# Norms by token tile, and the first chunk behind each norm with the tokens stationary

## The edit

Each norm is done tile by tile: squares, root, scaling, turn, parts and split of tile 0, then of tile 1. ACT makes the parts of even slices and DVE those of odd ones, into `nb2`; ACT copies four slices at a time to the high part, DVE subtracts. In each feed-forward the first gate and up chunks are loaded as two blocks, each of 4 feature slices of both, and computed by `rows_pass` with the tokens stationary and 512 weight columns moving; the result is copied to `rows0` by ACT and turned back by PE (`first_turn`). In the second input projection the column order changes: the chunk `fv` at 1024 comes first and is computed by tile halves. The turn of tile 0 stands ahead of the last product of the stage before it in norms 1, 2, 4 and 5; in norm 3 it stands after the last gate product, and the sigmoids of the two tiles stand apart, with table loads between them.

```diff
-            def row_hi(m, gain, shift):
-                for k in range(KT):
-                    act.wait_ge(sem("h_turned"), 4 * (m - 1) + k // 2 + 1)
-                    a_.activation(hh[:, k, :], h_of[m][:, k, :], ACT.Identity, bias=shift(k), scale=gain(k)).then_inc(sem("hhi_ready"), 1)
+            def row_part(m, t, k, gain, shift):
+                act.wait_ge(sem("h_turned"), 2 * (m - 1) + t + 1)
+                a_.activation(nb2[:, k, tile_of(t)], h_of(m, k, t), ACT.Identity, bias=shift(k), scale=gain(k)).then_inc(sem("part_act"), 1)
+            def row_hi(m, t, c):
...
+                a_.copy(hh[:, 4 * c:4 * c + 4, tile_of(t)], nb2[:, 4 * c:4 * c + 4, tile_of(t)]).then_inc(sem("hhi_ready"), 1)
+            def rows_hi(m, t, gain, shift):
...
+                for c in range(2):
+                    for k in (4 * c, 4 * c + 2):
+                        row_part(m, t, k, gain, shift)
+                    row_hi(m, t, c)
...
-            for n in range(3):
+            for n in range(2):
                 gate_sig(n)
-                if n:
-                    row_square(3, 0, n - 1)
-                    gain_square(0, n - 1)
-            hi(PGATE + 5)
-            gate_sig(3)
+            hi(PGATE + 4)
             a_.preload_act_table_set("natural_log_exp_and_others")
-            row_square(3, 1, 0)
-            gain_square(1, 0)
+            for n in range(2):
+                row_square(3, 0, n)
+                gain_square(0, n)
             gain_bias(0)
             gain_root(0)
-            row_square(3, 1, 1)
+            a_.preload_act_table_set("sigmoid_and_others")
+            for n in range(2, 4):
+                gate_sig(n)
+            a_.preload_act_table_set("natural_log_exp_and_others")
+            hi(PGATE + 5)
+            rows_hi(3, 0, lambda k: gain2[:, k:k + 1], lambda k: modT[:, k:k + 1])
+            for n in range(2):
+                row_square(3, 1, n)
+                gain_square(1, n)
             gain_bias(1)
-            gain_square(1, 1)
             gain_root(1)
-            row_hi(3, lambda k: gain2[:, k:k + 1], lambda k: modT[:, k:k + 1])
+            rows_hi(3, 1, lambda k: gain2[:, k:k + 1], lambda k: modT[:, k:k + 1])
...
             x_update(X_OUT2, 1, psA[:, 1, :], (sem("out_rows"), 4), 2)
+            row_scale(5, 0)
             x_update(X_OUT2, 2, psA[:, 2, :], (sem("wt_used"), OUT2 + 3), 2)
-            row_scale(5, 0)
+            row_parts(5, 0, lambda k: gain2[:, 16 + k:17 + k], lambda k: modT[:, 48 + k:49 + k])
+            row_lo(5, 0, 0)
             x_update(X_OUT2, 3, psA[:, 3, :], (sem("wt_used"), OUT2 + 4), 2)
+            row_lo(5, 0, 1)
+            lo(OUT2 + 5)
             row_scale(5, 1)
-            lo(OUT2 + 5)
-            row_lo(5, lambda k: gain2[:, 16 + k:17 + k], lambda k: modT[:, 48 + k:49 + k])
+            row_parts(5, 1, lambda k: gain2[:, 16 + k:17 + k], lambda k: modT[:, 48 + k:49 + k])
+            row_lo(5, 1, 0)
+            row_lo(5, 1, 1)
...
+            def rows_pass(b, bank, half, t, m):
+                have_hi(b)
+                pe.wait_ge(sem("hhi_ready"), h_at(m, t, half) + 1)
+                pe.wait_ge(sem("hlo_ready"), h_at(m, t, half) + 1)
+                wh, wl = (kview(x[b % 3], 4) for x in (whi, wlo))
+                for k in range(4):
+                    kk = 4 * half + k
+                    pe.matmul(bank, hh[:, kk, tile_of(t)], wh[:, k, :], start=(kk == 0), stop=False, skip_group_check=True)
+                    pe.matmul(bank, hl[:, kk, tile_of(t)], wh[:, k, :], start=False, stop=False, skip_group_check=True)
                 have(b)
+                for k in range(4):
+                    kk = 4 * half + k
+                    ins = pe.matmul(bank, hh[:, kk, tile_of(t)], wl[:, k, :], start=False, stop=(kk == KT - 1), skip_group_check=True)
+                return ins
...
             def ffn(b, f, m):
-                gemm_pair(b, [FIRST[f][0][:, FIRST[f][1 + n], :] for n in range(2)], m)
+                bank, turned = FIRST[f][0], FIRST[f][1]
...
+                rows_pass(b, bank[:, 0, :], 0, 0, m)
+                row_turn(m, 1)
+                rows_pass(b + 1, bank[:, 0, :], 1, 0, m).then_inc(sem("first_rows"), 1)
+                for n in range(2):
+                    rows_pass(b + n, bank[:, 1, :], n, 1, m).then_inc(sem("wt_used"), 1)
+                first_turn(0)
+                first_turn(1)
...
-            gemm_pair(IN2, [in2_bank(0), in2_bank(1)], 4)
-            head_mean(0)
-            for j in range(2, FOX):
+            pe.wait_ge(sem("hlo_ready"), h_at(4, 0, 1) + 1)
+            tok_half(IN2, in2_bank(0)[:, 0:S], 0)
+            row_turn(4, 1)
+            pe.wait_ge(sem("hlo_ready"), h_at(4, 1, 1) + 1)
+            tok_half(IN2, in2_bank(0)[:, S:2 * S], 1).then_inc(sem("wt_used"), 1)
+            for j in range(1, FOX):
```

More of the change, by code:

```diff
@@ L410, in ada, with pair @@
                 sp.dma_start(kview(adar[r], 2), adaw[:, k0:k0 + 2, c0:c0 + D]).then_inc(sem(f"ada{r}_loaded"), 16)
+            def pair(b, w1, w3, half):
+                return [(kview(raw[b % 3], 4)[:, :, 256 * n:256 * n + 256], w.rearrange("(k p) n -> p k n", p=P)[:, 4 * half:4 * half + 4, 0:256])
+                        for n, w in enumerate((w1, w3))]
             def ffn(b, f, w1, w3, w2):
-                load(b, cols(b, w1, 0))
-                load(b + 1, cols(b + 1, w3, 0))
+                for n in range(2):
+                    load(b + n, pair(b + n, w1, w3, n))
                 if f == 0:
@@ L470, in raw_count @@
                         if b >= IN2 + MISC_AT[m] and (b - IN2 - MISC_AT[m]) % 3 == 0)
+            extra += sum(1 for first in (FFN1, FFN2, FFN3) for n in (first, first + 1) if n <= b and n % 3 == b % 3)
             return 16 * (b // 3 + 1 + extra) + 16 * i
@@ L523, in gain_square @@
                 act.wait_ge(sem("xg_ready"), 2 * t + c + 1)
-                a_.activation(nbr2[:, t, side(c)], nbr[:, t, side(c)], ACT.Square,
+                a_.activation(f_s[:, c, :], nbr[:, t, side(c)], ACT.Square,
                               accum_out=st(sg_at + 2 * t + c)).then_inc(sem("gain_square"), 1)
@@ L531, in gain_bias @@
                 act.wait_ge(sem("gain_square"), 2 * t + 1)
[L532 to L535, removed]
+                a_.activation(st(gv_at + t), st(sg_at + 2 * t), ACT.Identity, bias=zero, scale=1.0 / D).then_inc(sem("gain_step"), 1)
@@ L537, in gain_root @@
+                a_.activation(st(ru_at + t), st(sq_at + 2 * t + 1), ACT.Identity, bias=st(rb_at + t), scale=1.0 / D).then_inc(sem("gain_step"), 1)
+                act.wait_ge(sem("gain_step"), 4 * t + 2)
+                a_.activation(st(gb_at + t), st(ru_at + t), ACT.Identity, bias=st(gv_at + t), scale=EPS).then_inc(sem("gain_step"), 1)
             def gain_root(t):
                 act.wait_ge(sem("gain_square"), 2 * t + 2)
-                act.wait_ge(sem("gain_bias"), t + 1)
-                a_.activation(st(gl_at + t), st(sg_at + 2 * t + 1), ACT.Ln, bias=st(gb_at + t), scale=1.0 / D).then_inc(sem("gain_log"), 1)
@@ L559, in _ @@
                 act.wait_ge(sem(f"x{t}_loaded"), 16)
[L560 to L563, removed]
+                a_.activation(xn[:, t, :], xr[:, t, :], ACT.Square, accum_out=row_sq[:, t:t + 1]).then_inc(sem("row_step"), 1)
+                act.wait_ge(sem("row_step"), 2 * t + 1)
+                a_.activation(row_ln[:, t:t + 1], row_sq[:, t:t + 1], ACT.Ln, bias=eps, scale=1.0 / D).then_inc(sem("row_step"), 1)
+                act.wait_ge(sem("row_step"), 2 * t + 2)
                 a_.activation(row_rs[:, t:t + 1], row_ln[:, t:t + 1], ACT.Exp, scale=-0.5).then_inc(sem("row_rs"), 1)
@@ L778, in step @@
                     hidden_hi(i + 1)
-                hi(b + 2)
+                for t in range(TT):
+                    act.wait_ge(*((sem("first_rows"), f + 1) if t == 0 else (sem("wt_used"), b + 2)))
+                    a_.copy(rows0[:, t, :], FIRST[f][0][:, t, :]).then_inc(sem("rows0_ready"), 1)
+                    if t == 0:
+                        hi(b + 2)
+                hi(b + 3)
                 if f:
                     act.wait_ge(sem("actf_ready"), FSTEP * f)
-                if f == 0:
-                    hi(b + 3)
                 first_gate()
-                if f:
-                    hi(b + 3)
                 hi(b + 4)
@@ L1053, in row_scale, with row_parts @@
                     if m == 3:
-                        v_.tensor_scalar(nbr2[:, t, side(c)], nbr[:, t, side(c)], st(gr_at + t), None, ALU.mult).then_inc(sem("h_scaled"), 1)
+                        v_.tensor_scalar(ada_t[:, side(c)] if t else f_low.rearrange("p a s -> p (a s)") if c else f_up.rearrange("p a s -> p (a s)"),
+                                         nbr[:, t, side(c)], st(gr_at + t), None, ALU.mult).then_inc(sem("h_scaled"), 1)
                     else:
                         v_.tensor_scalar(nbr[:, t, side(c)], xr[:, t, side(c)], st(rs_at + t), None, ALU.mult).then_inc(sem("h_scaled"), 1)
```

(168 more changed lines are left out.)

141 lines of the change are left out of this document (56 added, 85 removed).

## The computation

```python
x = x + mixer1(rmsnorm(x)) @ w_out
x = x + conv_glu(rmsnorm(x, norm_ffn_g), w_gate, w_up, conv, w_down)          # FFN1, norm 1
x = x + (p @ w_ple) * sigmoid(rmsnorm(x, norm_ple_g) @ w_ple_gate)            # gate, norm 2
x = rmsnorm(x, final_norm_g)
x = x + 0.5 * g0 * swiglu(modulate(x), ffn1_w1, ffn1_w3, ffn1_w2)             # FFN2, norm 3
x = x + g1 * (mixer2(modulate(x) @ w_in) @ w_out)                             # IN2, norm 4
x = x + 0.5 * g2 * swiglu(modulate(x), ffn2_w1, ffn2_w3, ffn2_w2)             # FFN3, norm 5
# modulate(x) = rmsnorm(x, g) * (1 + scale) + shift
```

## Baseline

| what | value |
|---|---|
| median of 3 runs | 1009.8 us (1009.45 to 1010.17) |
| the profiled execution: time, span | 1015.88 us, 1014.1 us |
| mean granted PE clock | 0.975 |
| busy PE, DVE, ACT | 948.5, 796.2, 535.0 us |
| chain that ended last | issue 41%, PE 35%, DVE 12%, DMA 5%, ACT 5% |

### Its profile

The page is one execution under the profiler, slowest core; times in us unless marked ns, Lnnn a source line. Parts: engine busy times, 40 slices in busy tenths (PEclk is TensorE's granted clock), DMA queues, the critical chain, the costliest instruction groups (busy, mean ns, idle before and its releaser), DMA issues.

```text
span 1014.1 us, 14293 instructions
## 1 busy us (share of the span) xinstructions
PE 948.5 (94%) x5619; PEld 828.6 (82%) x5619; DVE 796.2 (79%) x1062; ACT 535.0 (53%) x686; POOL 9.7 (1%) x13
## 2 busy tenths in 40 slices
PE   6989979999999998898999989999999989999993
PEld 6989847888888887787888878988889788888883
DVE  6797985698989876869999988888965887855552
ACT  4778265554454466735444447556476464444440
POOL 1000000000000000000000000000000000000000
PEclk9999998999999999798999999999999999999997
DMA  7653321677776757298998867553243658655621
GB/s 242 224 184 125 125 84 42 228 263 254 269 242 233 271 190 267 84 227 329 319 380 301 308 177 156 178 167 116 93 125 125 206 170 296 236 194 185 204 86 62
DMA packets 141305, 201.94 MB, mean 199 GB/s; under 512 B 13392, under 2 KB 111690, under 8 KB 141258
## 3 DMA queue, kind: packets, MB, share of 16 engines
q1 hardware_dynamic: 140730, 199.72, 59.9%
q0 software_dynamic: 528, 1.59, 0.5%
HBM read 200.23 MB, written 1.06 MB: 199 GB/s over the span
## 4 chain that ended last, share of the span: by engine, by line
issue 41%; PE 35%; DVE 12%; DMA 5%; ACT 5%; SPq 2%; POOL 0%; DVEq 0%; ACTq 0%; POOLq 0%
PE psX L1860 13%; PE psX L1825 7%; PE psA L2140 3%; PE psA L2141 3%; PE psA L2147 3%; DVE wlo L1023 3%; DMA scr<-in_ada_w 2%; ACT whi L500 2%; DMA raw<-in_w_in 1%; PE psX L1837 1%; DMA gate_rows<-modT 1%; PE psX L1839 1%; PE psX L1838 1%; DVE scr L1207 1%; SPq L374 1%
## 5 line engine op out<-in xcount | busy, mean ns | idle before, releaser
L1023 DVE TENSOR_TENSOR wlo<-raw,whi 128x2048 fp32r<-128x2048 f32 x151 | 345.1, 2287 | 80.4 <-ACT whi L500 80.1
L500 ACT CAST whi<-raw 128x2048 fp32r<-128x2048 f32 x150 | 285.9, 1911 | 119.3 <-PE psA L2147 80.9
L1860 PE MATMUL psX<-hboth,whi 128*128 128x512 f32 x960 | 228.4, 390 | 0.0
L1860 PEld LDWEIGHTS psX<-hboth,whi 128*128 128x128 f32 x960 | 178.1, 188 | 35.6
L1825 PEld LDWEIGHTS psX<-hboth,wlo 128*128 128x128 f32 x1184 | 151.0, 191 | 5.2 <-DVE wlo L1023 0.5
L1825 PE MATMUL psX<-hboth,wlo 128*128 128x256 f32 x1184 | 153.8, 283 | 0.3 <-DVE wlo L1023 0.3
L2140 PE MATMUL psA<-whi,oh 128*128 128x512 f32 x264 | 105.9, 401 | 7.0 <-DVE ol L1449 7.0
L757 ACT COPY scr<-psX 128x512 f32<-128x512 f32 x60 | 35.2, 587 | 137.3 <-PE psX L1825 137.3
L2141 PE MATMUL psA<-whi,ol 128*128 128x512 f32 x264 | 105.1, 398 | 0.0
L2147 PE MATMUL psA<-wlo,oh 128*128 128x512 f32 x264 | 68.6, 391 | 0.0
L2140 PEld LDWEIGHTS psA<-whi,oh 128*128 128x128 f32 x264 | 51.0, 193 | 17.5 <-ACT whi L500 4.1
(11 more groups left out here) (379 smaller groups left out, 1467.3 us busy)
## 6 DMA issues: line engine op xcount, KB each, us to landing
raw<-in_ffn_w SPq DMA_DIRECT2D x66, 1024.0 KB, 5.6
scr<-in_ada_w SPq DMA_DIRECT2D x36, 1024.0 KB, 7.8
raw<-in_w_in SPq DMA_DIRECT2D x33, 1024.0 KB, 5.5
raw<-in_w_ffn_gate SPq DMA_DIRECT2D x11, 1024.0 KB, 5.4
raw<-in_w_ffn_up SPq DMA_DIRECT2D x11, 1024.0 KB, 5.3
raw<-in_w_ffn_down SPq DMA_DIRECT2D x11, 1024.0 KB, 4.9
raw<-in_w_out SPq DMA_DIRECT2D x8, 1024.0 KB, 5.0
raw<-in_w_ple_gate SPq DMA_DIRECT2D x4, 1024.0 KB, 5.0
```

The costliest lines, as they stand in the source:

```text
L500: a_.copy(whi[b % 3][:, :], raw[b % 3][:, :]).then_inc(sem("hi_ready"), 1)
L1023: v_.tensor_tensor(wlo[b % 3][:, :], raw[b % 3][:, :], whi[b % 3][:, :].bitcast(F32), ALU.subtract).then_inc(sem("lo_ready"), 1)
L1860: pe.matmul(psX[:, 2 * n + t, :], kview(whi[b % 3], KT)[:, k, P * t:P * t + P], hboth[:, k, :, :].rearrange("p x s -> p (x s)"), start=(k ...
```

## Forecast, written ahead of the run

The prediction took TensorE to bound the stretches around the norms except where it waits for a norm. Its terms summed to about +8 us, cut to +5 for guessed overlaps, giving 1015 us, 8 in 10 between 1005 and 1022.

## On the chip

New time over old: 1.0213, so slower.

The change made the kernel slower: 1032.75 us (1031.79 to 1033.67, 4 runs) against 1009.98 us of the kernel before, timed beside it. The ratio is 1.0213, with a 95% interval from 1.0178 to 1.0249. The kernel before was timed beside three sets of runs, with medians of 1009.98, 1013.60 and 1014.98 us. Its profiled execution took 1015.88 us, so the two traces differ by only 17.8 us, 1014.1 against 1031.9, and it is these 17.8 us that can be placed.

A forecast was written before the change was run, and what follows sets the result against it.

The forecast's parts named there:

- second input projection, +3: At the fourth norm: tile 1 has only one 2.9 us half chunk to hide behind, 3 us slower.
- The sum of +8: All stages together: the forecast's terms add to about 8 us slower; +5 taken because several overlaps are guessed.
- ScalarE on the path before FFN2: Before the second feed-forward: ScalarE becomes the chain, from its second sigmoid's end at about 398.7 to 419.3.
- all eight squares: In ScalarE's chain before the second feed-forward: eight squares at about 0.75 each, 6.0 us.
- The gate projection, norm 2 included: At the gate projection: 1 us faster.
- +3.5: Before the second feed-forward: the chain ends at 430.5 against 427.08, 3.5 us slower.
- 1 to 3 for the clock: Before the second feed-forward: 1 to 3 us more if TensorE's longer idle time halves the clock again.
- the turning back of the first chunk: In each feed-forward: an ACT copy and eight PE transposes are added, about 1.5 us.
- Norm 1, forecast at -1: First feed-forward: tile 1's scaling stands behind a 2.3 us weight subtraction, yet the pair ends about 1 us earlier.
- Norm 5, forecast at +2: At the last feed-forward: TensorE waits twice, 2 us slower.
- The 20 us: Around the norms: about 20 us in all could be won from TensorE's waits and half-clock stretches.
- the waits that it names: TensorE's waits: 6.47 us before FFN2; 1.76, 2.02, 2.49 before FFN1, the second input projection and the last feed-forward.

## Afterwards

### Why the prediction was right on the side and wrong on the size

The forecast was 1015 us, in a range up to 1022, and slower with a chance of 0.67. The kernel took 1032.75 us. The side was right; the loss was over four times the one forecast.

**The main cause.** The fourth norm was split by token tile, in a place where PE has almost nothing to do beside it, and the first column chunk behind it was changed. With this part alone undone the kernel took 1021.38 us, 11.4 less, and the two stretches from the norm into the attention went back to their old lengths, 56.50 and 65.48 us instead of 65.03 and 69.27. What remains in that kernel's trace, 5.7 us, lies in the gate and the third norm, FFN2 and norm 5.

**The step that failed: "second input projection, +3".** The forecast saw one wait behind a half chunk of 2.9 us. The trace shows 12.3 us, in three pieces.

- Waits, 5.5 us. PE waits twice, 4.00 and 3.76 us instead of 2.02 and 0.29. The forecast let tile 1's norm hide behind tile 0's half chunk. But in PE's program tile 1's turn stands behind that half chunk, so that only the scaling is hidden; what follows the turn, parts, copy and subtraction, each on another engine, takes 3.76 us with PE idle, and the product needs all of it. The old pair of chunks started on the first slices. The first wait had no term in the forecast: tile 0's parts and its last subtraction stand in DVE's order behind residual updates of tile 1, by my estimate 1.8 of the 4.00 us.
- Half clock, 3.0 us. Behind each wait the granted clock was 0.61 and 0.64, and the half products took 4.43 and 4.37 us; with constant transposes in the waits they took 2.97 each at a clock of 1.00, and the stretch was 3.0 us shorter. The forecast charged the clock only before FFN2.
- The attention's start, 3.8 us. With the chunk at column 1024, `fv`, at the front only one chunk stands between the last key chunk and the first score, where there were two, and DVE is not through with the heads. The forecast had no term for the new column order. With the old order alone put back the attention took its old 65.5 us, but the norm took 2.7 us more, since tile 0's product was gone from it; the time was 1031.81 us.

The Trainium skill says in "TensorE: Matmul & The Clock Gate", section "HAM oscillation — how this bites in real kernels", that a TensorE which waits between bursts of matmuls runs the next burst at the half clock. The trace agrees at norm 4 behind the 4.00 us wait, with a granted clock of 0.61, and of 1.00 where the wait was filled with work; behind the 3.76 us wait the fall to the half clock came 1.2 us into the product.

**A term that was not in the sum: DVE's order inside FFN2, +2.1.** The change moves two pieces of the modulation matrix behind the hidden product, and PE waits for their sums 6.35 us, where another wait of 3.97 us went away. The forecast did not follow this. Yet with the pieces put back alone the kernel took 1032.47 us, no less: the stage got 2.8 us shorter and the next stretch 3.0 us longer.

**The sum of +8 was cut to +5** because some overlaps were guessed. The terms as they stand add up to between 7.5 and 9.5; guessing errs to both sides, and the traces gave 17.8.

**What was right, and what came out by luck.** Splitting the sigmoids of the two tiles did put ScalarE on the path before FFN2: in the trace it works without a gap from 397.91 us until tile 0's first copy at 412.48, and PE starts at 413.58. But the forecast also put all eight squares, and so tile 1's norm, ahead of PE's turn of tile 1; in the trace tile 1's squares come behind tile 0's copies, and PE turns tile 1 at 418.84 without a wait. The gate projection, norm 2 included, was forecast at -1 and cost 1.3; from there to FFN2's first wide product the forecast had +3.5 and 1 to 3 for the clock, and the trace has 3.1, of which 1.8 are waits (3.28 and 5.64 us instead of 6.47 and 0.66) and 1.25 the turning back of the first chunk, forecast at 1.5. The half clock cost about as much there as before, so nothing of the 1 to 3 showed. So the +4.4 for the whole stretch fits the forecast only because two misses cancel. Norm 1, forecast at -1, gave 2.1 us up to the first wide product, though 1.0 of that is already there in the first mixer, ahead of the norm. Norm 5, forecast at +2, cost 1.5. The 20 us that the forecast said could be won were not: the waits were split in two, not removed, and the waits that it names add up to 12.7 us; the rest, for the clock, was not worked out.

**What stays open.** The medians differ by 22.8 us and the traces by 17.8; the kernel before itself took between 1009.3 and 1017.3 us over the three sets. It goes with the clock: in one set of seven executions the mean granted clock is 0.978 and 0.979 in the two fastest (1009.3 and 1010.2 us) and 0.970 and 0.969 in the two slowest (1015.4 and 1015.9 us). The fastest of them left no trace, so where the clock was lost, and with it the 5 us that the traces do not place, is open. No run turned tile 1 ahead of tile 0's half product, so what that order alone costs is read from the trace and not tested.

### What to carry to other kernels

Splitting a norm by tiles needs work of the other tile that covers one tile's whole chain; count that chain in the order of each engine's program, weight casts and residual updates included, and look at which steps come behind the turn, for here the covering product stood ahead of the turn and left 3.76 us bare. Let the product start on the first slice rather than on the last step. A wait can cost twice, once standing and once at the lower clock behind it: here a wait of 4.00 us cost 1.5 more, while the old one of 2.02 us at the same place cost no clock. When a chunk is moved forward, look at what it covered where it stood.

### What the runs showed of the hardware that had not been expected

Constant transposes in place of standing still, 54 of them, cost nothing, since PE was waiting, and the two products behind them ran at a clock of 1.00 instead of 0.61 and 0.64: 3.0 us off that stretch. The length of a wait alone did not settle the clock behind it: at the fourth norm of the kernel before 2.02 us left it at 1.00, while at its first norm 1.76 us was followed by a stretch at 0.57. And a gain can be lost in the next stage: with the modulation pieces put back, FFN2 was 2.8 us shorter, and the stretch behind it was 3.0 us longer, with a wait of 1.57 us that was not there and its first half product at a clock of 0.50; this is seen and not tested.
